# Input projection of a decoder step: order of the first loads, a third staging buffer, and who rounds the weights

**Profiler page.** How to read it: one execution, slowest core, us unless ns; L and a number is a source line. 1 busy time by engine, 2 the same in 40 slices (tenths; PEclk the granted TensorE clock), 3 DMA queues, 4 the chain that set the end, 5 groups by cost and what they waited for, 6 DMA issues and landing times.

```text
span 10390.8 us, 141444 instructions
## 1 busy us (share of the span) xinstructions
PE 9450.8 (91%) x42008; PEld 6801.5 (65%) x42009; DVE 7043.7 (68%) x11477; ACT 4718.9 (45%) x7253; POOL 751.2 (7%) x624
## 2 busy tenths in 40 slices
PE   6989989976769999958999999999999999999996
PEld 5768868865324555535777777777777777777774
DVE  4445545558425565537888888888888888888885
ACT  1213346641101111112666666666666666666664
POOL 0100000011000000000000000000000000000001
PEclk9999989988779999969999999999999999999998
DMA  7321133333431111111333342333333342423333
GB/s 276 132 83 72 72 116 125 126 111 112 146 123 60 67 63 63 52 38 70 112 110 124 96 135 87 119 101 119 101 119 102 121 144 93 138 84 119 101 119 87
DMA packets 286130, 1101.36 MB, mean 106 GB/s; under 512 B 42899, under 2 KB 53254, under 8 KB 246118
## 3 DMA queue, kind: packets, MB, share of 16 engines
q1 hardware_dynamic: 177606, 756.89, 20.2%
q0 software_dynamic: 54576, 196.54, 8.1%
q10 hardware_dynamic: 53872, 147.02, 3.9%
HBM read 2722.46 MB, written 288.92 MB: 290 GB/s over the span
## 4 chain that ended last, share of the span: by engine, by line
PE 53%; SPq 0%; DMA 0%; issue 0%; DVE 0%; POOLq 0%; DVEq 0%; ACT 0%; POOL 0%; ACTq 0%
PE ex_hps L2807 20%; PE ex_yps L2807 16%; PE ex_hps L2819 15%; PE ex_tps L2795 3%; DMA out<-ex_y,ex_to 0%; SPq L2524 0%; SPq L2518 0%; DMA ex_xg<-x_rows,ex_idx 0%; SPq L2519 0%; DMA ex_gt<-slot_gates 0%; SPq L2541 0%; POOLq L2444 0%; SPq L2551 0%; DVE ex_y L2754 0%; DVE ex_lin L2762 0%
## 5 line engine op out<-in xcount | busy, mean ns | idle before, releaser
L2714 DVE TENSOR_TENSOR ex_w_lo<-ex_w,ex_w_hi 128x1024 fp32r<-128x1024 f32 x1500 | 1753.9, 1219 | 117.3 <-ACT ex_w_hi L2631 91.3
L2631 ACT ACTIVATE ex_w_hi<-ex_w 128x1024 fp32r<-128x1024 f32 x1500 | 1505.5, 1054 | 209.8 <-PE ex_hps L2807 193.9
L2819 PE MATMUL ex_hps<-ex_w,ex_xT 128*128 128x512 f32 x3600 | 1571.1, 593 | 2.2 <-ACT ex_xT_hi L2655 1.6
L2721 DVE TENSOR_TENSOR ex_w_lo<-ex_w,ex_w_hi 128x1024 fp32r<-128x1024 f32 x1192 | 1445.3, 1223 | 131.2 <-ACT ex_w_hi L2639 21.4
L2639 ACT ACTIVATE ex_w_hi<-ex_w 128x1024 fp32r<-128x1024 f32 x1192 | 1266.3, 1062 | 333.9 <-PE ex_hps L2807 277.8
L2819 PEld LDWEIGHTS ex_hps<-ex_w,ex_xT 128*128 128x128 f32 x3600 | 683.6, 190 | 805.1 <-issue 791.7
L2807 PE MATMUL ex_hps<-ex_w_hi,ex_xT_hi 128*128 128x512 f32 x3000 | 938.6, 394 | 0.0
L2807 PE MATMUL ex_hps<-ex_w_lo,ex_xT_hi 128*128 128x512 f32 x3000 | 927.3, 390 | 0.0
L2807 PE MATMUL ex_hps<-ex_w_hi,ex_xT_lo 128*128 128x512 f32 x3000 | 924.3, 389 | 0.0
L2807 PE MATMUL ex_yps<-ex_w_hi,ex_aT_hi 128*128 128x512 f32 x2384 | 747.6, 395 | 0.0
L2679 ACT ACTIVATE ex_hb<-ex_glu 128x1024 f32<-128x1024 f32 x150 | 176.2, 1175 | 1235.6 <-DVE ex_glu L2759 1235.6
(11 more groups left out here) (427 smaller groups left out, 13752.0 us busy)
## 6 DMA issues: line engine op xcount, KB each, us to landing
ex_w<-in_exp_w SPq DMA_DIRECT2D x648, 2048.0 KB
ex_w<-in_exp_w SPq DMA_DIRECT2D x644, 1024.0 KB
ex_b<-in_exp_b SPq DMA_DIRECT2D x162, 1024.0 KB
ex_b<-in_exp_b SPq DMA_DIRECT2D x161, 512.0 KB
dl_qkv<-z_rows SPq DMA_DIRECT2D x96, 512.0 KB
p_x<-in_x_prompt SPq DMA_DIRECT2D x64, 512.0 KB
out<-in_cache_swa_k SPq DMA_DIRECT2D x8, 4080.0 KB
out<-in_cache_swa_v SPq DMA_DIRECT2D x8, 4080.0 KB
```

The lines of the kernel that those rows point to most:

```text
L2631: act.activation(w_hi[:, u % RING, :], unit1(u), ACT.Copy).then_inc(u1_hi, 1)
L2714: dve.tensor_tensor(w_lo[:, u % RING, :], unit1(u), w_hi[:, u % RING, :], ALU.subtract).then_inc(u1_lo, 1)
L2721: dve.tensor_tensor(w_lo[:, (U1 + k) % RING, :], w2_sb[:, k, :], w_hi[:, (U1 + k) % RING, :], ALU.subtract).then_inc(u2_lo, 1)
L2819: ins = pe.matmul(h_ps[:, c * 512:(c + 1) * 512], xT[:, k, :], w1_sb[:, k, c * 512:(c + 1) * 512], start=(k == 0), stop=False, skip_group_ ...
```

**Starting point.**

| what | value |
|---|---|
| time, median of 3 runs | 10393.97 us (10389.65 to 10396.26) |
| span of the profiled execution | 10390.8 us |
| busy in the span: TensorE matmuls, VectorE, ScalarE | 91%, 68%, 45% |
| mean granted clock of TensorE | 0.955 |
| matmuls of the experts, lines 2807 and 2819, in the chain that ended last | 51% of the span |
| TensorE busy between 0 and 50, 50 and 100, 100 and 150 us | 1.94, 21.42, 48.81 us |
| TensorE busy between 150 and 300 us | 146.68 us of 150 |
| last product of part 0's first tile taken | 102.04 us |
| last product of part 0's last tile taken | 678.88 us |
| weights of part 1 requested | 686.22 us |

**Task.**

```
def rmsnorm(x, g):
    y = x * rsqrt(mean(x * x, axis=-1) + EPS)
    return y * g

z = rmsnorm(x, norm1) @ w_in          # (4160, 1024) @ (1024, 3088)
aq, ak, av, bq, bk, bv, br, blr = split(z)
aq, ak = rmsnorm(aq per head, a_q_g), rmsnorm(ak per head, a_k_g)
log_a = log_sigmoid(blr @ gla_w_a + gla_b_a) / 16
...
new_swa_k_sample = concat([cache_swa_k, ak])[:, -2048:]   # and the same for v: mostly a copy of the cache
```

**Change tried.** The first two tiles of x are requested at the head of SyncE's queue, around the norm's gain, which gets a semaphore of its own; the constants of the heads or of the gate follow. Three staging buffers take the place of two. ScalarE makes `w_hi`, eight pieces a chunk, and VectorE makes `w_lo` from each piece as it comes. The second tile's norm and scaling stand ahead of the last chunk's split, and the first tile's step leaves them out. The cache copies run in pairs 1 to 8 of the tiles instead of 0 to 7.

```diff
-        w_raw = ph.sb("w_raw", [P, 2, KD, CH])
+        w_raw = ph.sb("w_raw", [P, 3, KD, CH])
...
+        def steps(eng, step):
+
+            step(at(eng, 0), first=True)
+            step(at(eng, 1))
+            with eng.Fori(1, NT // 2) as it:
+                pair = Pair(eng, it)
+                for k in range(2):
+                    step(Turn(pair, k))
+            step(at(eng, NT - 1), more=False)
...
+            xr = x_prompt[0].rearrange("(t r) d -> t r d", r=P)
+            load_x(0, xr[0])
             sp.dma_start(g1c[:, :], norm1_g[0].rearrange("(k p) -> p k", p=P),
-                         allow_slow_non_contiguous=True).then_inc(const_in, 16)
+                         allow_slow_non_contiguous=True).then_inc(g_in, 16)
+            load_x(1, xr[1])
...
-                        sp.dma_start(new[0, bass.ds(it, 1), 0:WBUF - DEC_T].rearrange("o r h d -> (o r) (h d)"),
-                                     old[0, bass.ds(it, 1), DEC_T:WBUF].rearrange("o r h d -> (o r) (h d)")
+                        b = pair.value(1, -1)
+                        sp.dma_start(new[0, bass.ds(b, 1), 0:WBUF - DEC_T].rearrange("o r h d -> (o r) (h d)"),
+                                     old[0, bass.ds(b, 1), DEC_T:WBUF].rearrange("o r h d -> (o r) (h d)")
...
-            shifting = DEC_B if shifts else 0
+            shifting = DEC_B + 1 if shifts else 1
             if shifts:
-                with sp.Fori(0, DEC_B) as it:
+                with sp.Fori(1, DEC_B + 1) as it:
                     pair_of_loads(it, True)
...
+            def round_weights(c, lo, n):
+                act.wait_ge(w_loaded[c % 3], 16 * (c // 3 + 1))
+                for k in range(KD):
+                    act.activation(w_hi[:, k, lo:lo + n], w_raw[:, c % 3, k, 0:n], ACT.Copy, scale=g1c[:, k:k + 1]
+                                   ).then_inc(w_rounded, 1)
...
-            def step_a(t, more=True):
-                if more:
+            def step_a(t, more=True, first=False):
+                if more and not first:
                     norm_x(t.next)
...
-            for chunk in chunks[0:2]:
+            for chunk in chunks[0:3]:
                 load_weights(*chunk)
             norm_x(at(act, 0))
             take_x(at(act, 0))
-            for chunk in chunks[2:]:
-                act.wait_ge(w_split, chunk[0] - 1)
-                load_weights(*chunk)
-            step = step_b if part else step_a
-            all_steps(act, NT, step, lambda t: step(t, False))
+            act.wait_ge(g_in, 16)
+            if part:
+                round_weights(*chunks[0])
+                act.wait_ge(w_split, 1)
+                load_weights(*chunks[3])
+            for chunk in chunks[part:part + 2]:
+                round_weights(*chunk)
+            norm_x(at(act, 1))
+            round_weights(*chunks[part + 2])
+            steps(act, step_b if part else step_a)
...
-            dve.wait_ge(const_in, CONSTS_IN)
+            def split_weights(c, lo, n):
+                for k in range(KD):
+                    dve.wait_ge(w_rounded, KD * c + k + 1)
+                    ins = dve.scalar_tensor_tensor(w_lo[:, k, lo:lo + n], w_raw[:, c % 3, k, 0:n], g1c[:, k:k + 1],
+                                                   w_hi[:, k, lo:lo + n], ALU.mult, ALU.subtract)
+                ins.then_inc(w_split, 1)
+
             scale_x(at(dve, 0))
             take_x(at(dve, 0))
-
-            for c, lo, n in weight_chunks():
-                dve.wait_ge(w_loaded[c % 2], 16 * (c // 2 + 1))
-                for k in range(KD):
-                    dve.tensor_scalar(w_hi[:, k, lo:lo + n], w_raw[:, c % 2, k, 0:n], g1c[:, k:k + 1], None, ALU.mult)
-                dve.drain()
-                for k in range(KD):
-                    ins = dve.scalar_tensor_tensor(w_lo[:, k, lo:lo + n], w_raw[:, c % 2, k, 0:n], g1c[:, k:k + 1],
-                                                   w_hi[:, k, lo:lo + n], ALU.mult, ALU.subtract)
-                ins.then_inc(w_split, 1)
-            step = step_b if part else step_a
-            all_steps(dve, NT, step, lambda t: step(t, False))
+            chunks = weight_chunks()
+            dve.wait_ge(g_in, 16)
+            for chunk in chunks[0:part + 2]:
+                split_weights(*chunk)
+            scale_x(at(dve, 1))
+            split_weights(*chunks[part + 2])
+            steps(dve, step_b if part else step_a)
```

More of the change, by code:

```diff
@@ L266, in project @@
             hr = ph.sb("hr", [P, 2 * AH])
-        const_in, w_loaded, w_split = ph.load("const_in"), ph.loads("w_loaded"), ph.load("w_split")
+        const_in, g_in, w_split = ph.load("const_in"), ph.load("g_in"), ph.load("w_split")
+        w_loaded, w_rounded = ph.loads("w_loaded", 3), ph.load("w_rounded")
         consts, shifted = ph.load("consts"), ph.load("shifted")
@@ L284, in project @@
             heads_scaled, heads_done = ph.event("heads_scaled"), ph.event("heads_done")
-        CONSTS_IN = 3 * 16
+        CONSTS_IN = 2 * 16
         block = ctx.enter_context(nc.Block())
+        def steps(eng, step):
[6 more added lines that the diff above has]
+            step(at(eng, NT - 1), more=False)
         def weight_chunks():
@@ L295, in _, with load_x @@
             ph.grant(sp)
+            def load_x(p, rows):
+                sp.dma_start(x_sb[:rows.shape[0], p, :], rows).then_inc(x_loaded[p], 16)
+            xr = x_prompt[0].rearrange("(t r) d -> t r d", r=P)
+            load_x(0, xr[0])
             sp.dma_start(g1c[:, :], norm1_g[0].rearrange("(k p) -> p k", p=P),
-                         allow_slow_non_contiguous=True).then_inc(const_in, 16)
+                         allow_slow_non_contiguous=True).then_inc(g_in, 16)
+            load_x(1, xr[1])
             if part:
@@ L304, in _ @@
                                  g[0].unsqueeze(0).unsqueeze(0).to_broadcast([P, AH, AD])).then_inc(const_in, 16)
-            def load_x(p, rows):
-                sp.dma_start(x_sb[:rows.shape[0], p, :], rows).then_inc(x_loaded[p], 16)
-            xr = x_prompt[0].rearrange("(t r) d -> t r d", r=P)
             def pair_of_loads(it, shift):
@@ L354, in load_weights @@
             def load_weights(c, lo, n):
-                act.dma_start(w_raw[:, c % 2, :, 0:n], w_in[0][:, W0 + lo:W0 + lo + n].rearrange("(k p) n -> p k n", p=P)
-                              ).then_inc(w_loaded[c % 2], 16)
+                act.dma_start(w_raw[:, c % 3, :, 0:n], w_in[0][:, W0 + lo:W0 + lo + n].rearrange("(k p) n -> p k n", p=P)
+                              ).then_inc(w_loaded[c % 3], 16)
+            def round_weights(c, lo, n):
[3 more added lines that the diff above has]
+                                   ).then_inc(w_rounded, 1)
             def norm_x(t):
@@ L393, in step_a, with step_b @@
                 act.dma_start(Z[t.t][:, 0:ZC], z_sb[:, t.p, :]).then_inc(z_stored[t.p], 16)
-            def step_b(t, more=True):
+            def step_b(t, more=True, first=False):
                 p = t.p
-                if more:
+                if more and not first:
                     norm_x(t.next)
```

**Estimate beforehand.** The prediction took no engine as the bound at the start of both projection passes, but late rows and a late third weight chunk. Gains of 52 and 13 us gave 10394 - 65 = 10329 us, range 10312 to 10350.

**Effect.** About level: a run takes 0.43% less time than it did.

| what | before | changed |
|---|---|---|
| time, median of 4 runs each | 10395.11 us (10389.65 to 10396.68) | 10347.21 us (10346.2 to 10352.24) |
| ratio, 95% interval | 1 | 0.9957 (0.9944 to 0.9971) |
| span of the profiled execution | 10390.8 us | 10344.6 us |
| part 0: first tile's last product taken | 102.04 us | 64.43 us |
| part 1: weights requested | 686.22 us | 648.85 us |

The kernel is 0.43% faster by the ratio (0.29 to 0.56%); the forecast was 0.63%. Of the 46.2 us between the two spans, 37.6 us are there once the first tile of part 0 is through, and 37.4 us when part 1 requests its weights: in between both kernels keep the same pace. Part 1's own head gives 8.4 us more (750.04 - 686.22 = 63.82 us became 704.25 - 648.85 = 55.40 us). The next phase starts 46.4 us earlier, and nothing is won or lost behind it.

What follows compares the result with a forecast made beforehand.

Steps and rivals of the forecast that it cites:

- That the first tile is on the path and its gain stays: First pass: TensorE sets a constant pace after the first tile, so whatever that tile gains moves the end of the pass.
- Rows near 7 us, splits done near 40 us: Start of first pass: with x at its queue's head, rows land near 7 us; splits end near 40 us instead of 89.
- The first tile's last product near 50 us, 52 us gained: First pass: the first tile's last product, taken at 102.04 us before, falls near 50 us, a gain of 52 us.
- All chunks landed by about 25 us: First pass: all three weight chunks (6.3 MB) land by about 25 us, before a cache copy is moving.
- Rounding shared with ScalarE takes 3.25 us from every chunk: Weight splits: a chunk costs VectorE 5.39 us, not 3.25 + 5.39, as ScalarE rounds piece by piece ahead of it.
- 13 us in the second pass: Head of second pass: three times 3.25 us goes and the rows land a few microseconds sooner, 13 us gained.
- moved and not new: Added work: a second tile's scaling inside the splits, counted as moved, with no size of its own.
- The other terms: Second pass: three times 3.25 us goes from the splits, and the rows land a few microseconds sooner.
- The way to no gain, the third chunk landing near 75 us among the copies: First pass: chunks and a cache copy share queues, later row loads stall; 10385 us; within 0.2% given 0.05.
- The copies' later start: Cache copies: they start later by a few microseconds and keep their pace behind TensorE; no gain given.

**Why the prediction was right in its direction and wrong in its size.**

The main cause of the measured 47.9 us: the first tile of the attention columns' pass, on which TensorE's constant pace follows, is through at 64.43 us instead of 102.04 us (37.6 us), because its rows and its third weight chunk are there early; the head of the second pass gives 8.4 us more. The forecast was 65 us, 10329 us for the kernel. The missing 17 us are covered by one wait that it did not see: TensorE waits for the gains of the heads before its first product. With that wait alone left out the kernel took 10328.01 us, 67.6 us under the kernel before. That this meets the forecast is partly luck: the second pass still gave less than forecast, and the first tile, through at 43.48 us and not at 50, made up for it. The measured 10347.21 us does lie inside the stated range, near its slow end of 10350 us, but no term of the forecast stood for this wait.

- **That the first tile is on the path and its gain stays**: right. 37.6 us were won at the first tile and 37.4 were left at the end of the pass, some 580 us later. With the wait left out too, the first tile ended 21.0 us earlier and the pass 21.3.
- **Rows near 7 us, splits done near 40 us**: right. ScalarE squared the rows at 8.58 us and found them there; the last split of the first pass ended at 37.67 us.
- **The first tile's last product near 50 us, 52 us gained**: this step failed. It went from the splits straight to the products. TensorE has another wait ahead of them, in both kernels: for two broadcasts of 256 KB, made of 2048 pieces of 256 bytes. They had landed at 44.37 us, 6.7 us after all splits were done and 21.9 us after the first one. Before the change VectorE waited for them too, and the rows, behind them in the same queue, were worked on only at 37.18 us, so TensorE's wait was not the last to end and no row of that profile named it. The change took that wait off VectorE alone. Loading the gains in 256 pieces had them there at 19.16 us, and the first product at 22.95 us. The Trainium skill, "DMA: Bandwidth & Descriptors", section "Specifications", gives 512 bytes as the least size for full rate. No run here changed the size of a piece, the 256 early ones were of 256 bytes too, and in the kernel with two staging buffers, where the constants alone moved between 18 and 22 us, the engines were busy for only 7.2% of the time.
- **All chunks landed by about 25 us**: the third was 6 us later, at 31.53 us. It did not matter, as the wait was longer.
- **Rounding shared with ScalarE takes 3.25 us from every chunk**: right in size, wrong in place for the first pass. With VectorE doing both halves again, the first pass lost 1.1 us, as its last split ended at 47.32 us, while TensorE, which had waited until 44.72 us, was still at the first chunk; the second pass lost 8.4.
- **13 us in the second pass**: 8.4 us were measured. The term called "moved and not new", the second tile's scaling, was mis-sized: it takes 3.3 us (679.59 to 682.89) between the splits, on the path. Before, it ran behind the last split, beside TensorE's second chunk: from the splits' end to that chunk's product it was 9.24 us with the scaling there and 9.62 us without it. The other terms held: three times 3.25 us went, and from the weights' request to the rows' squaring it was 8.73 us instead of 11.20. With the scaling taken off these give 8.9 us instead of 13, of which small gaps took another 0.5. This is read from the traces and was not run by itself.
- **The way to no gain, the third chunk landing near 75 us among the copies**: not in this kernel, but close to it. With two staging buffers and the request at 22.88 us, behind the issue of the first copy at 19.36 us, the chunk was there at 70.11 us, and the kernel took 10367.37 us, 20.2 us more. The forecast was right that the third chunk has to be requested early, and that is what the third buffer does.
- **The copies' later start**: the forecast gave it no gain of its own, and the copies put back to the first pair made no difference (ratio 0.9958 against 0.9957).

By single reversals the gain therefore rests on three parts of like size: the third buffer (20.2 us), the order of the loads (17.8 us: 10365.0 us with the first rows behind the constants again) and the shared rounding (13.5 us by the medians, 9.5 of it seen in the two passes). They overlap and need not add up to 47.9 us.

**What to carry to other kernels.**

Before costing a change that brings data earlier, list every wait at the head of each engine, also those for things that another engine uses: here a wait that a longer one had covered stood in no row. Constants that are broadcast in small pieces belong behind what the first product needs, or in fewer pieces, and no engine should wait for constants that it doesn't read. When a slow load is mended, ask what stood behind it in the queue, since that starts earlier too: with the gains in 256 pieces the first copy started near 20 us, and the third chunk was rounded at 38.05 us instead of 31.53.

**What the runs showed of the hardware.**

Two queues that both have work can share the DMA engines by packets, not by bytes. With the constants in 256 pieces, 62 packets of the copies' queue and 61 of the weights' went between 20 and 30 us, 3.48 MB and 0.12 MB; with two staging buffers 122 and 119 between 39 and 50 us; in the changed kernel, where the other queue still held 256-byte constants, 666 and 663 between 20 and 30 us, and there the weights got 1.36 of 1.53 MB. The Trainium skill, "DMA: Bandwidth & Descriptors", section "Queues, rings and completion order", says that each engine takes turns between the queues at the granularity of a packet, and these counts, in the profile's packets, agree. Not every stretch shows it: with two staging buffers 136 and 274 went between 50 and 60 us. The copies go in packets of some 65 KB: of the 123 packets of the first stretch 70 were under 8 KB, which leaves 53 for nearly all of the 3.48 MB. A load cut into 2 KB packets beside them thus got only 3 to 6% of the bytes (0.12 of 3.60 MB, 0.24 of 3.74 MB).

Small pieces can be slow while the engines are nearly idle: with two staging buffers 306 constants of 256 bytes were all that went between 18 and 22 us, at 7.2% of the engines. At that pace 2048 of them take 27 us, by estimate. What sets the pace stays open.

A request can also stand still beside free engines: issued at 22.88 us in that kernel, it moved 13 packets between 23 and 39 us, while the engines were busy for 0.22 of the time between 25 and 30 us and the other queue was at its small pieces. What holds it stays open.
